# Second layer: query blocks and halves of the output product inside the attention loop, and a fused score instruction

**Profiler page.** One profiled execution on the slowest core, in us unless ns is written; L12 is line 12 of the kernel. 1 busy time (PEld: TensorE's weight loads), 2 busy tenths in 40 slices (PEclk: granted clock), 3 DMA queues, 4 the chain that ended last, 5 costly groups with the idle time before them and its releaser, 6 DMA issues.

```text
span 1644.9 us, 25202 instructions
## 1 busy us (share of the span) xinstructions
PE 1513.6 (92%) x9959; PEld 1162.7 (71%) x9959; DVE 830.1 (50%) x1305; ACT 596.1 (36%) x1048; POOL 192.0 (12%) x191
## 2 busy tenths in 40 slices
PE   7997899999789999889999899899898989999997
PEld 6775899999469999888989754444657864444544
DVE  6877576667767666685567411111555542111213
ACT  4555454444555444534544211111423521111111
POOL 1000332222514322300000000000200000000000
PEclk9997999999999999989999799999999989999998
DMA  9041354555124445435511699999724159999993
GB/s 390 2 154 51 142 205 154 198 193 205 52 98 159 178 181 204 154 113 195 198 59 52 256 387 429 428 429 428 296 103 154 52 232 424 429 429 429 428 428 136
DMA packets 28752, 379.72 MB, mean 231 GB/s; under 512 B 3446, under 2 KB 4854, under 8 KB 5888
## 3 DMA queue, kind: packets, MB, share of 16 engines
q1 hardware_dynamic: 27312, 373.99, 56.9%
q0 software_dynamic: 928, 4.30, 0.7%
q10 hardware_dynamic: 432, 0.32, 0.1%
HBM read 377.51 MB, written 1.09 MB: 230 GB/s over the span
## 4 chain that ended last, share of the span: by engine, by line
PE 65%; DMA 16%; DVE 11%; ACT 3%; POOL 2%; issue 2%; SPq 0%; DVEq 0%; POOLq 0%; ACTq 0%
DMA ring<-w_expert_dram 15%; PE psum L1478 13%; PE psum L1049 12%; PE psum L1051 12%; PE psum L1050 12%; PE psum L1471 2%; PE psum L1071 2%; DVE weight_low L2054 2%; POOL xn L996 1%; PE psum L1460 1%; PE psum L1371 1%; PE psum L1369 1%; PE psum L1370 1%; PE psum L1262 1%; ACT x_high L1656 1%
## 5 line engine op out<-in xcount | busy, mean ns | idle before, releaser
L1049 PE MATMUL psum<-x_high,weight_low 128*128 128x256 f32 (+1 forms) x1304 | 384.5, 295 | 34.3 <-DVE weight_low L2054 13.5
L1051 PE MATMUL psum<-x_high,weight_high 128*128 128x256 f32 (+1 forms) x1304 | 376.2, 289 | 0.0
L1050 PE MATMUL psum<-x_low,weight_high 128*128 128x256 f32 (+1 forms) x1304 | 376.0, 288 | 0.0
L2054 DVE TENSOR_TENSOR weight_low<-ring,weight_high 128x1024 fp32r<-128x1024 f32 x195 | 254.6, 1318 | 129.8 <-ACT weight_high L1625 129.3
L1049 PEld LDWEIGHTS psum<-x_high,weight_low 128*128 128x128 f32 x1304 | 251.7, 193 | 49.3 <-issue 21.0
L1478 PE MATMUL psum<-ring,xn 128*64 128x512 f32 x1152 | 259.8, 606 | 21.7 <-DMA ring<-w_expert_dram 21.5
L1625 ACT ACTIVATE weight_high<-ring 128x1024 fp32r<-128x1024 f32 x195 | 204.2, 1054 | 156.6 <-PE psum L1051 133.4
L1051 PEld LDWEIGHTS psum<-x_high,weight_high 128*128 128x128 f32 x1304 | 252.4, 194 | 0.0
L1050 PEld LDWEIGHTS psum<-x_low,weight_high 128*128 128x128 f32 x1304 | 251.3, 193 | 1.6 <-issue 1.2
L1478 PEld LDWEIGHTS psum<-ring,xn 128*64 128x64 f32 x1152 | 90.5, 140 | 187.4 <-issue 187.4
L1050 PE MATMUL psum<-hidden_low,weight_high 128*128 128x272 f32 (+1 forms) x512 | 145.8, 285 | 0.0
(11 more groups left out here) (323 smaller groups left out, 2061.0 us busy)
## 6 DMA issues: line engine op xcount, KB each, us to landing
ring<-w_expert_dram SPq DMA_DIRECT2D x108, 2048.0 KB, 16.3
ring<-w_dense_dram SPq DMA_DIRECT2D x68, 2048.0 KB, 8.2
arena<-scratch_dram POOLq DMA_DIRECT2D x1, 3328.0 KB, 23.3
constants_sb<-constants_dram SPq DMA_DIRECT2D x1, 1559.5 KB, 11.9
hT<-x_dram SPq DMA_DIRECT2D x1, 1088.0 KB, 5.1
out_dram<-xn SPq DMA_DIRECT2D x8, 128.0 KB, 1.8
constants_sb<-constants_dram SPq DMA_DIRECT2D x1, 848.0 KB, 15.2
arena<-scratch_dram POOLq DMA_DIRECT2D x1, 832.0 KB, 13.8
```

What stands on the lines that cost most here:

```text
L1049: pe.matmul(o, wl[:, c % 4, cols], high, start=start, stop=False)
L1050: pe.matmul(o, wh[:, c % 4, cols], low, start=False, stop=False)
L1051: return pe.matmul(o, wh[:, c % 4, cols], high, start=False, stop=stop)
L2054: v.tensor_tensor(split_view(wl, (name, j), c), quarter_view((name, j), q), split_view(wh, (name, j), c).bitcast(F32), ALU.subtract).then_ ...
```

**Starting point.**

- time, median of 3 runs (lowest to highest): 1642.81 us (1642.01 to 1643.01)
- profiled execution: its time; its span in the trace: 1646.81 us; 1644.9 us
- TensorE matmul (PE) busy: 1513.6 us, 92% of the span
- VectorE (DVE) busy: 830.1 us, 50%
- ScalarE (ACT) busy: 596.1 us, 36%
- GpSimd (POOL) busy: 192.0 us, 12%
- mean granted TensorE clock: 0.961 of full speed
- split of a weight quarter on VectorE (line 2054): 1318 ns each, 195 of them

**Reference program.**

```python
def _window_gqa(q, k, v, sinks, table):
    ...
    def block(qb, start):
        ...
        visible = jnp.concatenate([jnp.ones((nq, N_META), bool), band_ok], axis=1)
        ...
        bias = _rel_bias(table, qpos, kpos, A_HEADS, REL_HEADS)
        ...
        s = jnp.einsum('bqkgd,bskd->bkgqs', qb, kc).astype(jnp.float32) * scale + bias[None]
        s = jnp.where(visible, s, NEG_INF)
        sink_col = jnp.broadcast_to(sink[None, :, :, None, None], s.shape[:-1] + (1,))
        p = jax.nn.softmax(jnp.concatenate([s, sink_col], axis=-1), axis=-1)[..., :-1]
        return jnp.einsum('bkgqs,bskd->bqkgd', p.astype(vc.dtype), vc)

def _odd_mixer(h, w_in, w_out, sinks, table):
    B, L, _ = h.shape
    qc, kc, vc = jnp.split(h @ w_in, ODD_SPLITS, axis=-1)
    ...
    oc = _window_gqa(qc, kc, vc, sinks, table)
    return oc.reshape(B, L, ODD_MIX) @ w_out

# second layer of the decoder
hn = _rmsnorm(h, norm_attn[i])
h = h + _odd_mixer(hn, w_in_odd[o], w_out_odd[o], sinks[o], rel_table)
h = h + _sq_relu_mlp(_rmsnorm(h, norm_mlp[i]), w_up[i], w_down[i])
```

**Modification.**

1. Second layer: the key block, the sum of squares and the value block (now a three-part product too, turned by TensorE) come first, then two query blocks. One loop of 19 steps then holds the 16 units, the other six query blocks, the first half of the output product (over the first four of eight feature chunks) and parts of the second half.
2. The bias table is held times 8. GpSimd adds the band mask to the whole table once, before the fold of the second layer's norm; bias of the meta keys and the sink go to a small table of their own.
3. Score sum and maximum become one VectorE instruction, which writes the negated, scaled sum and its minimum: in the second layer (two pieces for each head: 17 columns, then 256), in the first layer's four differential heads, and in the last attention.
4. Some areas of SBUF move, the second layer's last input tile is loaded before the other two, and part of the constants is loaded during the second MLP.

```diff
+    UNITS1 = [(j, t) for j in range(8) for t in range(2)]
+    N1 = len(UNITS1)
+    BLOCK1 = {0: 2, 1: 3, 3: 4, 5: 5, 7: 6, 9: 7}
+    HALF1 = {12 + n: n for n in range(4)}
+    SPLIT1 = {10: (0, 1, 2), 11: (3,), 13: (4,), 15: (5,), 17: (6,)}
...
+        block(("kc", 0), 2, 0)
+        plan_sum(2, 0)
+        block(("vc", 0), 2, 1)
+        put(("kdup1", 0), 1)
+        put(("kdup1", 1), 2)
+        block(("qc", 0), 0, 0)
+        put(("vturn1", 0), 3)
+        block(("qc", 1), 0, 1)
+        for s in range(N1 + 3):
+            if s < N1:
+                put(("score1", s), 2 * (s % 2), 2 * (s % 2) + 1)
+            if s in BLOCK1:
+                block(("qc", BLOCK1[s]), BLOCK1[s] // 4, BLOCK1[s] % 4)
+            if s in HALF1:
+                n = HALF1[s]
...
+            if 2 <= s < N1 + 2:
+                put(("turn1", s - 2), 4, 5)
+            if pv1(s) is not None:
+                put(("pv1", pv1(s)))
+        for n in range(4):
+            put(("out1", n), n)
+            plan_quarter("out1", n // 2, 2 + n % 2, count["full"])
+            uses["out1", n]["quarter"] = len(quarters) - 1
+
...
         fold(1)
-        squares(0)
-
         pool.wait_ge(dve_drained, uses["ob", 7]["drained"])
         src = bass.AP(A["scratch"].tensor, A_HEADS * NREL, [[1, P], [NREL, C_HEADS], [1, TW]])
         pool.dma_start(bias_c, src).then_inc(bias_c_loaded, 16)
+        squares(0)
+
         pool.wait_ge(bias_c_loaded, 16)
+        pool.wait_ge(small_loaded, 48)
+
+        for t in range(2):
+            at = query_column(META + P * t)
+            pool.tensor_copy(bias_m[:, :, t, 1:META + 1], keys_of(bias_c, at)[:, :, 0:META])
+            ins = pool.tensor_scalar(bias_m[:, :, t, 0:1], sinks.unsqueeze(2), 8.0, None, ALU.mult)
+        ins.then_inc(meta_saved, 1)
+        pool.wait_ge(meta_saved, 1)
+        for j in range(8):
+            pool.tensor_tensor(bias_c[:, 2 * j:2 * j + 2, :], bias_c[:, 2 * j:2 * j + 2, :],
+                               const("maskt").unsqueeze(1).to_broadcast([P, 2, TW]), ALU.add).then_inc(bias_masked, 1)
         fold(2)
-
...
-        for s, (j, t) in enumerate(UNITS1):
...
-            pool.tensor_tensor(b[:, :, 0:T0], keys_of(bias_c[:, 2 * j:2 * j + 2, :], at),
-                               const("maskc", 2)[:, t, :].unsqueeze(1).to_broadcast([P, 2, T0]),
-                               ALU.add).then_inc(biasm_ready, 1)
-            pool.tensor_copy(b[:, :, T0:SW], sinks[:, 2 * j:2 * j + 2].unsqueeze(2)).then_inc(biasm_ready, 1)
         fold(3)
...
-        for n in range(4):
-            columns(("in1", n), xhr, xlr, REAL, "norm2" if n == 0 else None)
-            if n == 1:
-                sums(2)
-        columns(("in1k", 0), xh, xl, T0)
-        w = weights(("in1", 2))
-        got(("in1k", 0))
+        columns(("kc", 0), xh, xl, T0, "norm2")
+        sums(2)
+        columns(("vc", 0), xh, xl, T0)
+        got(("kc", 0))
         for x in range(2):
             o = take(("kdup1", x))
             pe.matmul(o[:, 0:T0], const(f"dup{x}"), kcraw, start=True, stop=True).then_inc(psum_full, 1)
-        pe.wait_ge(xn_ready, xn_base[2] + 8)
+        def queries1(j):
+
+            o = take(("qc", j))
+            c0 = uses["qc", j]["quarter"]
+            pe.wait_ge(wl_ready, c0 + 1)
+            for k in range(KC):
+                mm = three(o[:, 0:REAL], c0, k, slice(k * P, (k + 1) * P), xhr[:, k, :], xlr[:, k, :], k == 0, k == KC - 1)
+            mm.then_inc(psum_full, 1)
+
+        def scores1(s):
+            j, t = UNITS1[s]
+            if t == 0:
...
+                mm = pe.matmul(psum[:, 2 * (s % 2) + m, 0:SW], qc[64 * m:64 * m + 64, j, t * P:t * P + P],
+                               kc[64 * m:64 * m + 64, j // 4, :], start=True, stop=True)
+            mm.then_inc(psum_full, 1)
+
+        def turn1(s):
+            take(("turn1", s))
+            pe.wait_ge(probs_ready, N0 + s + 1)
...
+        def values1(j):
+            o = take(("pv1", j))
+            got(("vturn1", 0))
...
+                                   pT1[0:kb - ka, j % 2, m, kt, :], start=(kt == 0), stop=(kt == 2))
...
         for kt, (a, b) in enumerate(KT):
-            rows(("vc", kt), w, P, P, xn, a, b)
-        got(("in1", 3))
-        got(("vc", 2))
+            mm = pe.transpose(o[0:b - a, kt * P:(kt + 1) * P], vcraw[:, a:b], const("ident"))
+        mm.then_inc(psum_full, 1)
+        queries1(1)
+        pe.wait_ge(zero_col, 1)
         got(("kdup1", 1))
-        pe.wait_ge(zero_col, 1)
-        attention("att1", UNITS1,
-                  lambda j: qc[:, j, :], lambda j: kc[:, j // 4, :],
-                  lambda j, kt, m: vc[:, kt, 64 * (j // 4):64 * (j // 4) + 64],
-                  pT1, [(0, P), (P, REAL)], SW, REAL, lambda j: False, len(UNITS0))
+        def half_product1(key, chunks, first, last):
+
+            o = take(key) if first else psum[:, uses[key]["banks"][0], :]
+            c0 = uses[key]["quarter"]
+            pe.wait_ge(wl_ready, c0 + 1)
+            for k in chunks:
...
+                    w = slice(2 * P * (k % 4) + P * c, 2 * P * (k % 4) + P * c + P)
+                    mm = pe.matmul(o[:, c * REAL:(c + 1) * REAL], wl[:, c0 % 4, w], xhr[:, k, :],
+                                   start=(first and k == chunks[0] and c == 0), stop=False, skip_group_check=True)
...
+        for s in range(N1 + 3):
+            if s < N1:
+                scores1(s)
+            if s in BLOCK1:
+                queries1(BLOCK1[s])
+            if s in HALF1:
+                half_product1(("out1a", HALF1[s]), range(4), True, True)
+            if s == N1 + 1:
+                for n in range(2):
+                    half_product1(("out1", n), (4, 5), True, False)
+            if 2 <= s < N1 + 2:
+                turn1(s - 2)
+            if s == N1 + 2:
+                for n in range(2, 4):
+                    half_product1(("out1", n), (4, 5), True, False)
+            if pv1(s) is not None:
+                values1(pv1(s))
         for n in range(4):
-            columns(("out1", n), xhr, xlr, REAL, "att1" if n == 0 else None)
+            half_product1(("out1", n), (6,), False, False)
+        for n in range(4):
+            half_product1(("out1", n), (7,), False, True)
         mlp(1)
...
+        v.tensor_scalar(relrow[:, 0:512], full("relrow_a")[0:H, :], 8.0, None, ALU.mult).then_inc(dve_drained, 1)
+        v.tensor_scalar(relrow[:, 512:NREL], full("relrow_b")[0:H, 0:NREL - 512], 8.0, None, ALU.mult).then_inc(dve_drained, 1)
...
-            b = keys_of(bias_a[0:n, j, :], query_column(QT[t][0])).unsqueeze(1).to_broadcast([n, 2, T0])
-            v.scalar_tensor_tensor(out=S0[0:n, s % 3, :, :], in0=o[0:n, :, 0:T0], scalar=0.125, in1=b,
-                                   op0=ALU.mult, op1=ALU.add).then_inc(dve_drained, 1)
-            v.wait_ge(dve_drained, uses["score0", s]["drained"])
-            v.tensor_reduce(nm[0:n, par, :], S0[0:n, s % 3, :, :], AX.X, ALU.max, negate=True).then_inc(max_ready, 1)
+            b = keys_of(bias_a[0:n, j, :], query_column(QT[t][0]))
+            for m in range(2):
+                ins = v.tensor_tensor_reduce(out=S0[0:n, s % 3, m, :], in0=o[0:n, m, 0:T0], in1=b, scale=-0.125,
+                                             scalar=-NEG, op0=ALU.add, op1=ALU.min, accum_out=nm[0:n, par, m:m + 1])
+            ins.then_inc(dve_drained, 1)
...
+        stay_ahead(("kc", 0))
+        v.wait_ge(sum_drained, SUMS[2])
+        v.reciprocal(rms[:, 1, :], rms[:, 0, :]).then_inc(r_ready, 1)
+        v.wait_ge(r_ready, INVERSE[2])
+        v.tensor_tensor(kcraw, full(("kc", 0))[:, 0:T0], rms[:, 1, :], ALU.mult).then_inc(dve_drained, 1)
+        stay_ahead(("vc", 0))
+        v.tensor_tensor(vcraw, full(("vc", 0))[:, 0:T0], rms[:, 1, :], ALU.mult).then_inc(dve_drained, 1)
         for x in range(2):
...
+        evict1(0)
+        evict1(1)
+        for s in range(N1 + 3):
+            if s < N1:
+                o = full(("score1", s))
+                if s >= 3:
+                    v.wait_ge(psum_full, uses["turn1", s - 3]["full"])
+                j, t = UNITS1[s]
+                if t == 0:
+                    v.wait_ge(bias_masked, j + 1)
+                at = query_column(META + P * t)
+                for m in range(2):
+                    ins = v.tensor_tensor_reduce(out=S1[:, s % 3, m, 0:META + 1], in0=o[:, m, 0:META + 1],
+                                                 in1=bias_m[:, 2 * j + m, t, :], scale=-0.125, scalar=-NEG, op0=ALU.add,
+                                                 op1=ALU.min, accum_out=nms[:, s % 2, m:m + 1])
+                ins.then_inc(least, 1)
+                v.wait_ge(least, s + 1)
+                for m in range(2):
+                    ins = v.tensor_tensor_reduce(out=S1[:, s % 3, m, META + 1:SW], in0=o[:, m, META + 1:SW],
+                                                 in1=keys_of(bias_c[:, 2 * j + m, :], at)[:, META:T0], scale=-0.125,
```

(152 more changed lines are left out.)

196 lines of the change are left out of this document (57 added, 139 removed).

**Effect.** New time over old: 0.9949, so faster.

The changed kernel takes 1636.73 us in the median of seven runs (1631.41 to 1638.04), the kernel before 1642.81 us in the median of seven (1640.09 to 1646.67). The medians lie 6.1 us apart. The ratio over all these runs is 0.9949, with a 95% interval of 0.9938 to 0.9961: a gain of 0.4 to 0.6%, or 6.4 to 10.2 us.

The account below looks back on a forecast made before the run. The prediction took TensorE's work to bound the second layer, with VectorE allowing no more. Savings of 9 us there, 4 us in the first layer and some 2 us in the last attention gave 1628 us, between 1615 and 1640.

Parts of the forecast that it names:

- the loop: Second layer: woven part starts near 405.5 us with 80.3 us of TensorE work, and with few stalls ends near 487.
- The added wait for the fold: Second layer's start: the sum of squares behind the key block needs GpSimd's fold, which ended at 395.0 us.
- that the end of the output product counts: Second layer: attention and output product end near 487 instead of 496 us, counted as 9 us saved.
- the mask on GpSimd: Adding the band mask to the bias table on GpSimd: the prediction names no cost for it.
- the first layer: First layer: the fused form saves about 0.6 us in each of twelve units, of which perhaps half arrives: 4 us.
- the last attention: Last attention: the change gives some 2 us.
- the price of the fused form in the second layer: Second layer, VectorE: four fused instructions per unit cost an estimated 1.2 us where sum and maximum took 1.44.
- The strongest counter-case: Second layer: fused accumulator costs 0.2 us, clock falls after fold wait, woven part 95 us, kernel 1648 us; slower 0.09.

**Why the prediction was right in its sign and too high in its gain.**

The change made the kernel 6.1 us faster in the medians (1642.8 to 1636.7 us), and 6.4 to 10.2 us by the ratio of all runs; 1628 us was forecast, a gain of 15, with a range of 1615 to 1640 that holds the time. The gross gain was larger than forecast, and losses that the forecast had put at nothing took more than half of it back. The main cause of the measured outcome is that TensorE, which bounds these stages, lost most of its waits inside the second layer's attention (14.4 of 53.6 us without work before, 2.8 of 69.0 us in the loop) and ran the first layer with shorter waits at a higher clock, but got longer waits at the places where the stages meet. In the traces the first layer gained 8.0 us, the second layer up to the last product of its output 10.9, and the last attention 3.1. Of these 22.0 us the first MLP took back 5.9 and the step into the second MLP 6.2. Stages that the change leaves alone took another 1.1 us, which leaves 8.8 us between the two profiled executions.

- *Right: the loop; its start in part by luck.* The forecast was a start of the loop 24.5 us after the first rounding of the stage's input, and 81.5 us of loop and output product. Measured: 24.1 us (378.85 to 402.92) and 80.1 us (402.92 to 483.05). Within the 24.1 us two misses cancel. The sum of squares behind GpSimd's fold started 11.3 us after the first rounding (390.16), and not 14.0 as in the kernel before; values, two query blocks and keys then took 12.8 us and not some 10, with the clock at 0.51 from 388 to 395 us. The added wait for the fold was foreseen; it was 6.7 us. It is only in part a loss: with the sum of squares moved behind two query blocks the loop starts 3.5 us earlier in the stage, and 1.7 us of that are left at the end, since the keys need the sum anyway. That the woven order, and not the fused instruction, emptied the waits of this attention is read from the trace and not tested by a run of its own: VectorE's price for sum and maximum of a unit stayed the same (1.49 us, 1.44 before).
- *Failed: that the end of the output product counts.* The forecast read 487 in place of 496 us as 9 us saved. The last product ended 104.2 us after the first rounding, 10.9 us sooner than before (115.1), but the second MLP's first product came 5.0 us after it and not 1.3, and the products up to its sum of squares took 14.1 us and not 11.7, at a clock of 0.79 against 1.00. That is 3.7 + 2.5 us given back, and 4.7 us remain. The four output pieces end together and hold all four buffers of split weights to the end, so four residual additions and three weight splits follow one another on VectorE, from 481.1 to 487.4 us, before the MLP's input is ready. With two pieces finished early, and nothing else changed, the wait was 2.1 us and the stage up to that sum of squares 4.4 us shorter.
- *Missed: the mask on GpSimd.* The forecast put at nothing what laying the mask into the table costs, and gave no reason; GpSimd is off the path there. Its eight additions ran from 354.6 to 374.4 us without a gap and slowed the subtractions on VectorE that feed TensorE from 0.43 to 2.2 us; TensorE stood 2.8 us and then ran at a clock of 0.5 to 0.6. The first MLP took 205.8 us in place of 199.9. With the same additions in gaps between earlier blocks it took 199.0 us, and the kernel 0.9918 of the time before (0.9902 to 0.9933) in place of 0.9949.
- *Too small: the first layer.* Twelve units at 0.6 us, of which half would arrive, made 4 us; it was 8.0. From the first differential head on, VectorE's busy time fell by 5.6 us (51.87 to 46.29), and in the 41 us ahead by 1.7 us; together that is about the 7.2 us of the forecast. But TensorE's time without work in the same stretch, 69.3 us long before the change, fell only from 14.3 to 11.4 us, less than the 4 us of the forecast. The other 5.1 us are a lower busy time for the same products, from 54.99 to 49.91 us, as the granted clock rose from 0.80 to 0.89; the forecast had no term for that. With the two instructions put back the first layer ended at 181.2 us again, where it had ended at 181.1 before and at 173.1 with the change, and the clock was 0.78.
- *Too small by 1 us: the last attention*, 3.1 us in place of 2. No run isolates it; VectorE's busy time there fell from 14.9 to 10.7 us. The stage behind it, which the change doesn't touch, was 2.6 us longer in this execution; in the six profiles its part from the first products of the experts took 312.8 us without the change and 311.6 to 315.4 us with it, so this is no cost of the change.
- *Off in size, without effect: the price of the fused form in the second layer.* The estimate was 1.2 us for a unit's four instructions; they take 1.49 us, since each is followed by an accumulator read of 83 ns and the larger takes 0.48 us. VectorE still had room, 51.7 of 69.0 us busy in the loop. The strongest counter-case was a woven part of 95 us, behind a slow fused form and a clock that falls after the wait for the fold. The clock did fall there, to 0.86 from the first rounding of the stage to the loop, but the 95 us did not come: in the loop TensorE was busy for 66.2 of 69.0 us at full clock.

**What to carry to other kernels.**

When a stage is woven so densely that TensorE never waits inside it, look at its two ends: which buffers does the last piece hold, and what has to be ready when the next stage begins? Finish pieces one after another rather than all at once, so that the next weights can be prepared behind them. An engine that is off the path isn't free: put its long runs over SBUF where the engine that feeds the path has slack, for the same eight additions cost 5.9 us in one place and close to nothing in another.

**What the hardware showed that was not expected.**

TensorE's clock makes a short wait dear, and not each time alike. Four profiles, of the changed kernel and of three variants, have a wait of 2.8 us in the first MLP. Behind it the granted clock fell to 0.50 of full speed, the lower of its two levels of 1.2 and 2.4 GHz: for some 6 us in one of them, for some 3 us in two, and not at all in the fourth. Behind a wait of 2.3 us near the start of the same stage, which all six profiles have, it fell in four of them (0.91 over 20 us) and stayed at 1.00 in two, the fourth of those profiles among them. The MLP took 204 to 206 us in the three and 201.5 in the fourth. The Trainium skill says of the same gate that the number of slow matmuls at the start of a kernel varies from run to run ("TensorE: Matmul & The Clock Gate", § What's actually happening). These traces show such a variation behind waits in the middle of a kernel, and it makes one execution a poor measure of a change of some microseconds: seven runs of the changed kernel lay between 1631.4 and 1638.0 us.
